# Reciprocal roots of the norms as a logarithm and an exponential on ScalarE

### What does this kernel compute?

```python
def _rmsnorm(x, g):
    xf = x.astype(jnp.float32)
    y = xf * lax.rsqrt(jnp.mean(xf * xf, axis=-1, keepdims=True) + RMS_EPS)
    return (y * g.astype(jnp.float32)).astype(x.dtype)

def _layernorm(x, g, b):
    xf = x.astype(jnp.float32)
    mu = jnp.mean(xf, axis=-1, keepdims=True)
    var = jnp.mean(jnp.square(xf - mu), axis=-1, keepdims=True)
    y = (xf - mu) * lax.rsqrt(var + LN_EPS)
    return (y * g.astype(jnp.float32) + b.astype(jnp.float32)).astype(x.dtype)

# layer 0: x += conv_mixer(rmsnorm(x)), with a layernorm inside; x += swiglu(rmsnorm(x))
# layer 1: x += sgu_mixer(rmsnorm(x)), with a layernorm of v inside; x += swiglu(rmsnorm(x))
# then y = rmsnorm(x)
```

### Which lines change?

The root on ScalarE becomes Ln(x + eps), followed by Exp(-0.5 times that) in place, which is the reciprocal root; the Exp waits for the Ln through a semaphore. VectorE's reciprocal is taken out and VectorE waits for the Exp. This is done for all 25 RMS norms and, in the same form, for RS2, RS24 and SDV. The PSUM bank of the sums is released by the Ln, as it was by the root.

```diff
@@ scalar(): root(st, t)
-            nc.scalar.activation(out=RSTD[:, :n], in_=bank(("n", st, t))[:, :n], func=AF.Sqrt, bias=EPS_RMS,
+            nc.scalar.activation(out=RSTD[:, :n], in_=bank(("n", st, t))[:, :n], func=AF.Ln, bias=EPS_RMS,
                                  scale=1.0).then_inc(ROOT.sem, ROOT.tick(("n", st, t)))
+            ACT.wait_ge(ROOT, ("n", st, t))
+            nc.scalar.activation(out=RSTD[:, :n], in_=RSTD[:, :n], func=AF.Exp,
+                                 scale=-0.5).then_inc(RSQ.sem, RSQ.tick((st, t)))
@@ scalar(): ln_fin(h)
-            nc.scalar.activation(out=RS2[:, :], in_=RS2[:, :], func=AF.Sqrt, bias=EPS_LN,
-                                 scale=1.0).then_inc(MISC.sem, MISC.tick(("std", h)))
+            nc.scalar.activation(out=RS2[:, :], in_=RS2[:, :], func=AF.Ln, bias=EPS_LN,
+                                 scale=1.0).then_inc(MISC.sem, MISC.tick(("ln", h)))
+            ACT.wait_ge(MISC, ("ln", h))
+            nc.scalar.activation(out=RS2[:, :], in_=RS2[:, :], func=AF.Exp,
+                                 scale=-0.5).then_inc(MISC.sem, MISC.tick(("std", h)))
...
@@ vector(): recip(st, t)
-            n = TILES[t][1]
-            DVE.wait_ge(ROOT, ("n", st, t))
-            nc.vector.reciprocal(out=RSTD[:, :n], in_=RSTD[:, :n]).then_inc(RSQ.sem, RSQ.tick((st, t)))
             DVE.wait_ge(RSQ, (st, t))
@@ vector(): ln_fin(h)
             DVE.wait_ge(MISC, ("std", h))
-            nc.vector.reciprocal(out=RS2[:, :], in_=RS2[:, :]).then_inc(LNV.sem, LNV.tick(("rs", h)))
-            DVE.wait_ge(LNV, ("rs", h))
...
```

More of the change, by code:

```diff
@@ L766, in sample_ln @@
             ACT.wait_ge(HIS, ("sl",))
-            nc.scalar.activation(out=RS24[:, :], in_=RS24[:, :], func=AF.Sqrt, bias=EPS_LN,
-                                 scale=1.0).then_inc(MISC.sem, MISC.tick("std4"))
+            nc.scalar.activation(out=RS24[:, :], in_=RS24[:, :], func=AF.Ln, bias=EPS_LN,
+                                 scale=1.0).then_inc(MISC.sem, MISC.tick("ln4"))
+            ACT.wait_ge(MISC, "ln4")
+            nc.scalar.activation(out=RS24[:, :], in_=RS24[:, :], func=AF.Exp,
+                                 scale=-0.5).then_inc(MISC.sem, MISC.tick("std4"))
         def silu(st, s, j, t, i):
@@ L908, in vgelu @@
                 ACT.wait_ge(VST, ("c", 4, 0))
-                nc.scalar.activation(out=SDV[:64, 4, :], in_=MV[:64, 4, 1:2], func=AF.Sqrt, bias=EPST[:64, 1:2],
-                                     scale=1.0).then_inc(MISC.sem, MISC.tick(("sd", 4)))
+                nc.scalar.activation(out=SDV[:64, 4, :], in_=MV[:64, 4, 1:2], func=AF.Ln, bias=EPST[:64, 1:2],
+                                     scale=1.0).then_inc(MISC.sem, MISC.tick(("lnv", 4)))
+                ACT.wait_ge(MISC, ("lnv", 4))
+                nc.scalar.activation(out=SDV[:64, 4, :], in_=SDV[:64, 4, :], func=AF.Exp,
+                                     scale=-0.5).then_inc(MISC.sem, MISC.tick(("sd", 4)))
                 ACT.wait_ge(VST, ("v4",))
@@ L914, in vgelu @@
                 ACT.wait_ge(VST, ("c", t, 3))
-                nc.scalar.activation(out=SDV[:, 0:4, :], in_=MV[:, 0:4, 1:2], func=AF.Sqrt, bias=EPS_LN,
-                                     scale=1.0).then_inc(MISC.sem, MISC.tick(("sd", t)))
+                nc.scalar.activation(out=SDV[:, 0:4, :], in_=MV[:, 0:4, 1:2], func=AF.Ln, bias=EPS_LN,
+                                     scale=1.0).then_inc(MISC.sem, MISC.tick(("lnv", t)))
+                ACT.wait_ge(MISC, ("lnv", t))
+                nc.scalar.activation(out=SDV[:, 0:4, :], in_=SDV[:, 0:4, :], func=AF.Exp,
+                                     scale=-0.5).then_inc(MISC.sem, MISC.tick(("sd", t)))
         for gi, grp in enumerate(M1_GROUPS):
@@ L1178, in vector @@
         DVE.wait_ge(MISC, "std4")
-        nc.vector.reciprocal(out=RS24[:, :], in_=RS24[:, :]).then_inc(HIS.sem, HIS.tick("rs4"))
-        DVE.wait_ge(HIS, "rs4")
         nc.vector.tensor_tensor(out=HCV[:], in0=HCV[:], in1=MEAN4[:].unsqueeze(1).broadcast_to([128, 8, 64]),
@@ L1306, in vnorm @@
             DVE.wait_ge(MISC, ("sd", t))
[L1307 to L1311, removed]
             DVE.wait_ge(CL[1], "in")
```

### What did one profiled run look like?

The page is one execution under the profiler, slowest core; times in us unless marked ns, Lnnn a source line. Parts: engine busy times, 40 slices in busy tenths (PEclk is TensorE's granted clock), DMA queues, the critical chain, the costliest instruction groups (busy, mean ns, idle before and its releaser), DMA issues.

```text
span 1763.1 us, 22865 instructions; the slowest of 8 cores (1740.0 to 1763.1 us)
## 1 busy us (share of the span) xinstructions
PE 1529.1 (87%) x8314; PEld 727.1 (41%) x8314; DVE 936.9 (53%) x1328; ACT 392.5 (22%) x612; POOL 263.6 (15%) x158
## 2 busy tenths in 40 slices
PE   4788847869899999999994898698999999999983
PEld 1354423423344444444441444344444444444431
DVE  3389747664534344343448676755635252525267
ACT  3143563542211111111110323222110101010111
POOL 4186436510000000000002011001000000000011
PEclk9899978987779999999997998898999999999996
DMA  8772273560304223131124842314423131313013
GB/s 184 160 163 56 66 155 56 91 141 0 48 1 85 36 38 43 30 48 13 25 32 112 183 128 72 96 48 91 60 37 49 25 48 25 49 25 49 1 49 149
DMA packets 128131, 121.88 MB, mean 69 GB/s; under 512 B 5684, under 2 KB 115508, under 8 KB 126968
## 3 DMA queue, kind: packets, MB, share of 16 engines
q0 software_dynamic: 50800, 48.60, 19.7%
q1 hardware_dynamic: 77224, 71.83, 14.0%
HBM read 140.83 MB, written 29.88 MB: 97 GB/s over the span
## 4 chain that ended last, share of the span: by engine, by line
PE 74%; DVE 15%; issue 5%; ACT 4%; DMA 2%; SPq 0%; POOL 0%; DVEq 0%; ACTq 0%
PE ps L332 65%; DVE HT L967 3%; PE ps L365 3%; DVE RSTD L961 3%; PE ps L416 2%; PE ps L343 2%; DVE PR L1027 2%; DVE XT L1080 1%; ACT CONV L749 1%; DVE YF L1365 1%; DVE HCV L1069 1%; DVE HT L1335 1%; DVE VB L1321 1%; DMA XT<-xt 1%; DVE CONV L1054 1%
## 5 line engine op out<-in xcount | busy, mean ns | idle before, releaser
L332 PE MATMUL ps<-HT,RB 128*128 128x512 bf16 x3328 | 761.2, 390 | 38.4 <-ACT RSTD L664 15.8
L332 PEld LDWEIGHTS ps<-HT,RB 128*128 128x128 bf16 x3328 | 328.1, 100 | 442.4 <-issue 103.4
L332 PE MATMUL ps<-HID,RB 128*128 128x512 bf16 (+1 forms) x1600 | 297.5, 344 | 15.3 <-DVE XT L1080 14.1
L1080 DVE TENSOR_TENSOR XT<-ps,XT 128x512 f32<-128x512 f32 (+1 forms) x480 | 269.8, 593 | 56.9 <-PE ps L332 56.4
L332 PEld LDWEIGHTS ps<-HID,RB 128*128 128x128 bf16 x1600 | 137.0, 98 | 174.7 <-issue 29.6
L1099 DVE TENSOR_TENSOR HID<-ps,SG 128x512 bf16<-128x512 f32 (+1 forms) x110 | 64.0, 597 | 249.8 <-PE ps L332 244.1
L1099 DVE TENSOR_TENSOR HID<-ps,SGB 128x512 bf16<-128x512 f32 (+1 forms) x110 | 63.8, 596 | 242.4 <-PE ps L332 241.9
L1387 POOL TENSOR_TENSOR W<-IDS,WV 128x1152 bf16<-128x1152 bf16 x64 | 154.8, 2450 | 58.8 <-PE ps L416 50.6
L365 PE MATMUL ps<-HT,RA 128*128 128x512 bf16 x512 | 126.7, 406 | 29.1 <-DVE HT L967 19.0
L780 ACT ACTIVATE SG<-ps 128x512 f32<-128x512 f32 (+1 forms) x110 | 57.5, 522 | 394.4 <-PE ps L332 394.1
L780 ACT ACTIVATE SGB<-ps 128x512 f32<-128x512 f32 (+1 forms) x110 | 57.3, 522 | 385.4 <-PE ps L332 384.6
(11 more groups left out here) (131 smaller groups left out, 986.4 us busy)
## 6 DMA issues: line engine op xcount, KB each, us to landing
RB<-wsc_in SPq DMA_DIRECT2D x12, 1024.0 KB, 5.7
RB<-w_gate POOLq DMA_DIRECT2D x10, 1024.0 KB, 10.3
RB<-w_up POOLq DMA_DIRECT2D x10, 1024.0 KB, 12.4
RB<-w_down POOLq DMA_DIRECT2D x9, 1024.0 KB, 16.7
y_p<-YF SPq DMA_DIRECT2D x8, 1024.0 KB, 3.9
RA<-w_pw POOLq DMA_DIRECT2D x12, 512.0 KB, 9.9
XT<-xt SPq DMA_DIRECT2D x6, 1024.0 KB, 10.2
RB<-wsc_out SPq DMA_DIRECT2D x6, 1024.0 KB, 9.2
```

What stands on the lines that cost most here:

```text
L332: ins = nc.tensor.matmul(out, l, r, start=(i == 0), stop=(i == n - 1))
L1080: nc.vector.tensor_tensor(out=XT[:, m, t0:t0 + n], in0=o[:, :n], in1=XT[:, m, t0:t0 + n], op=ALU.add).then_inc(RES.sem, RES.tick(key))
```

### What were the times without the change?

| | before |
|---|---|
| time, median of 3 | 1749.54 us (1747.17 to 1749.87) |
| profiled execution: its own time / its span | 1765.22 us / 1763.1 us |
| PE busy | 1529.1 us (87%) |
| DVE busy | 936.9 us (53%) |
| ACT busy | 392.5 us (22%) |
| POOL busy | 263.6 us (15%) |
| chain that ended last, by engine | PE 74%, DVE 15%, issue 5%, ACT 4%, DMA 2% |

### Did it help?

The kernel now needs 2.8% less time.

The changed kernel took 1702.34 us (median of 3), against 1749.54 us before. The ratio is 0.9718, with a 95% interval of 0.9675 to 0.9761: 49 us less (1749.54 x 0.0282), where 34 us less was predicted and the range ended at 1706 us. Timed a second time in another session it gave 0.9734 (0.9716 to 0.9753), 47 us. In some executions of either kernel a die runs at a lower clock and the time is some per cent longer; the ratios leave these out, while the median of 3 has one of them among its three (1845 us).

What follows compares the result with a forecast made beforehand. TensorE was taken to set the end in most of the kernel, with norms adding where it runs dry. 37 us plus 2.6 us, less 6 us, made 34 us: 1716 us, range 1706 to 1743 us.

Steps and rivals of the forecast that it cites:

- One table for Ln and Exp: ScalarE's norms: Ln and Exp come from one shared activation table, without extra loads; given 2 chances in 3.
- The rival: Two tables: 1.28 us loads before Exp and some Lns, most long path norms gain 1.4 us; shared table had 2 in 3.
- worst case: Two tables at their worst: about 41 extra loads, 52 us, against some 40 us gained, near 1758 us; slower given 0.04.
- 2.7 us per long norm on the path: Long norms TensorE waits for: 3.35 us of reciprocal goes, about 0.60 us of Exp and perhaps 0.1 us wait come.
- No term for TensorE's clock: Matmuls behind norm waits: the prediction counted only shorter waits and gave no size for a change of clock.
- 37 us for fourteen RMS norms: About 14 of the 20 long norms lie on the chain of waits and gain about 2.7 us each.
- 2.6 us for the layernorms: The two RS2 norms of the convolution gain 1.75 less about 0.45 us each; RS24 and SDV give nothing.
- Forty for the waits: Shorter waits for norms: 37 us from fourteen long norms and 2.6 us from the two RS2 norms, before deductions.
- Six us off for other waits: 6 us deducted from the gain because other waits, such as VectorE's multiplications, take over part of it.

### Why the direction was right and the size was wrong

The main cause of the gain is the shorter way from the sum of squares to the normalised tile. A reciprocal of 512 columns took 3351 ns on VectorE, the Exp that replaces it 629 ns on ScalarE plus 0.09 us for its wait, and TensorE stands still for a large part of such chains. With 2.73 us of copies put between Ln and Exp of every long norm, VectorE still relieved, the kernel took 0.9966 of the kernel before, so that 43 of the 49 us were given back. That VectorE is 59 us less busy is worth little by itself. A fifth of the gain is TensorE's clock: over four cores, spans became 51 us shorter on average, of which TensorE stood idle for 41 us less and did the same matmuls in 10 us less.

**One table for Ln and Exp: right.** The prediction gave this two chances in three, from a load ahead of the first square that also served the root. The trace after has 43 table loads, as the one before, ten of them in front of the norms' Ln, and none in front of an Exp. "ScalarE: Activation LUTs" in the Trainium skill says the same in its section "Table sets: the hidden batching unit": Ln followed by Exp needs one load, since one set holds both. The rival, with extra loads of 1.28 us and a time near 1740 us, didn't come about. Its worst case was added up wrongly: 52 us of loads less 40 us gained give 1762 us, not 1758, and more where waits are taken over.

**2.7 us per long norm on the path: right.** The wait of TensorE for tile 1 of stage f0 fell from 4.31 to 1.57 us. Where ScalarE can work ahead, while VectorE still has four long instructions of the gating stage to do, the reciprocal went away whole, 3.8 us from one norm to the next (14.20 to 10.43 us).

**No term for TensorE's clock: the step that failed.** The sum was 37 us for fourteen RMS norms and 2.6 us for the layernorms, 40 us, less 6 us that other waits would take over, 34 us in all, and 49 us was measured. It priced the waits alone and put what TensorE does after a wait at nothing. The runs show about 10 us there. Its granted clock fell to the lower level in the wait of 4.31 us, and the 32 matmuls behind it took 9.58 us; behind the wait of 1.57 us they took 7.07 us. With fillers at four waits of stage f0 in the old kernel, its norms unchanged, the time fell to 0.9962, by 6.6 us. With stage f0 alone put back to the reciprocal, the changed kernel was 17 to 19 us slower, where its four long norms explain at most 10.8 us. By the traces, 5 us of the clock's share lie in f0 and 5 us in the gating stage, and next to none elsewhere.

**Forty for the waits: right in sum, by luck in its parts.** TensorE's idle time fell by 41 us, but not where the prediction had it.

- The chain of waits follows one path back and leaves out norms that run beside it. On core 5, from which it was read, the reciprocal of tile 1 of stage f0 isn't in it, and the way from that norm to the next became 5.4 us shorter. On core 3 of the same execution it is in, and the very first norm is not.
- The very first norm gave nothing: on core 3 the first product after it started at 26.90 us before and at 27.09 us after, since its eight multiplications on VectorE, which run beside instructions of GpSimd there, took 13.22 us instead of 10.36.
- The gating stage gave most, 15 us of idle time over six long norms; the way through f1, where TensorE works 97% of the time, gave nothing.
- The last stage gave 6 us where four norms should have given 11. Two of its four groups of multiplications now run beside a square of GpSimd and take 8.72 and 7.48 us instead of 5.39, 5.4 us more. With 2.73 us of copies put in ahead of them, they start about when the square ends and take 5.39 and 5.77 us.
- The 2.6 us for the convolution's layernorms can't be found: with these put back the convolution's stage was 10.0 us shorter than before, against 10.1 us.

**Six us off for other waits: no row behind it, and half right.** It named VectorE's multiplications, and these did take over about 8 us, 2.9 in the first norm and 5.4 in the last stage. But the other norms made up for it, and the 41 us are what was left. Taken off the 40, the 6 us made the miss larger: with 10 us for the clock, the sum would have been 44 us with them and 50 us without, and the 49 us measured lie at the second.

The profile before could have told of the clock. It was granted at 0.84 in the 21 us around that wait and at 1.00 in the 10 us from 491 us on, where TensorE worked without a wait.

The Trainium skill, "TensorE: Matmul & The Clock Gate", section "What's actually happening", says that the array has two clock levels, 1.2 and 2.4 GHz, and is set back to the lower one when it has been idle. The traces agree as to the direction: the stretch with the 4.31 us wait ran at 0.84 of the full level on average, and the same stretch with the wait filled at 1.00.

What stays open: why the convolution's other three long norms gave 10 us, 3.4 each and not 2.7; and how far the clock's 5 us in the gating stage would come by fillers alone, since these were tried in stage f0 only. That the multiplications stretch because of GpSimd is read from the traces and from the run with the copies; no run moved GpSimd's instructions.

### What carries over to other kernels?

Where TensorE stands still for a norm, count the whole way from the statistics to the first normalised tile: a reciprocal of 512 columns on VectorE (3.35 us) costs more there than Ln and Exp on ScalarE together (0.69 and 0.63 us), provided that both come with the table that the root needed anyway. Price the matmuls behind a wait at the clock that they are granted in the old trace and at full clock in the new one, where the wait becomes short; in this kernel that added about 10 us to a gain of 40. A deduction for waits that "will take over" needs a row that names such a wait. Look too at what the instruction after the removed one will now run beside: here VectorE's multiplications moved under GpSimd's squares, and half of the last stage's gain was lost.

### What did the runs show of the hardware?

- The reciprocal on VectorE took 3351 ns for 512 columns, 1754 ns for 256 and 554 ns for 64 (fp32), about 6.2 ns for each column more, while a multiplication of three operands of 512 columns took 0.74 us.
- An activation on ScalarE that waits for the one before it started 0.08 to 0.09 us after that one's end.
- Matmuls that compute nothing can make a kernel faster: 68 of them took 6.6 us off this one.
- VectorE's multiplications of two SBUF tensors (0.74 us for 512 columns) took up to 4.09 us in the last stage and 8.58 us at the start (core 3) when they ran beside an instruction of GpSimd; a reciprocal in place beside GpSimd took its usual 3.35 us.
- The granted clock fell to 1.2 GHz within a wait of 4.31 us and was back at 2.4 GHz some 5 us after the matmuls had started again; behind a wait of 1.57 us it had not fallen.
